# A clear of a 128 by 128 buffer behind each gate scatter on GpSimd

## The diff under test

One line is added in the helper that sends a scatter. `step` sends an instruction and makes GpSimd wait on a semaphore until it is done. `zeros` is the 64 KB source of the zero fill; after the fill nothing reads it. The order in which cells are dealt out, and their pacing, are as before.

```diff
@@ def scatter(cell)
                 nc.gpsimd.indirect_dma_start(out=gate_cells,
                                              out_offset=bass.IndirectOffsetOnAxis(ap=scat_idx[:, b, k:k + 1], axis=0),
                                              in_=scat_gate[:, b, k:k + 1], in_offset=None).then_inc(scattered[b], 16)
+                step(nc.gpsimd.memset(zeros[:], 0.0))
```

## What the kernel has to compute

```python
s_top, i_top = lax.top_k(scores, 16)                  # scores: tokens x 8 heads x 2 x 128 keys
cand = s_top[:, :, 0, :, None] + s_top[:, :, 1, None, :]
best, pos = lax.top_k(cand.reshape(T, 8, 256), 16)
expert_idx = jnp.take_along_axis(cand_idx, pos, axis=-1)
gates = jax.nn.softmax(best, axis=-1)
act = gelu(einsum('td,tkd->tk', h, expert_u[expert_idx]))
out = einsum('tk,tkd->td', act * gates, expert_v[expert_idx])
```

## Baseline

| what | value |
|---|---|
| time, median of 3 | 1825.4 us (1821.79 to 1831.04) |
| profiled execution: its own time | 1834.44 us |
| its span | 1832.7 us |
| granted TensorE clock, mean | 0.991 |
| TensorE (PE) busy | 1786.2 us, 97% |
| VectorE (DVE) busy | 1259.2 us, 69% |
| GpSimd (POOL) busy | 1031.9 us, 56% |
| ScalarE (ACT) busy | 747.5 us, 41% |
| chain that ended last | PE 90% |

### One profiled run, no edit

How to read it: one execution, slowest core, us unless ns; L and a number is a source line. 1 busy time by engine, 2 the same in 40 slices (tenths; PEclk the granted TensorE clock), 3 DMA queues, 4 the chain that set the end, 5 groups by cost and what they waited for, 6 DMA issues and landing times.

```text
span 1832.7 us, 25762 instructions
## 1 busy us (share of the span) xinstructions
PE 1786.2 (97%) x9402; PEld 1513.0 (83%) x9402; DVE 1259.2 (69%) x2436; ACT 747.5 (41%) x1257; POOL 1031.9 (56%) x771
## 2 busy tenths in 40 slices
PE   9999999999999999999899999998999999999998
PEld 6777778887988888888799999897888878888886
DVE  5334262113588999898677777772598988888886
ACT  5734463222243333323365565553443333333331
POOL 6531424353252557777766677665588867777410
PEclk9999999999999999999899999999999999999999
DMA  5764633235132344444244454445999999999971
GB/s 191 253 217 137 200 111 103 81 106 181 58 116 76 127 152 131 149 141 153 90 159 139 145 168 139 141 152 191 338 369 373 391 371 387 366 362 371 371 273 69
DMA packets 189967, 368.69 MB, mean 201 GB/s; under 512 B 27905, under 2 KB 109953, under 8 KB 189714
## 3 DMA queue, kind: packets, MB, share of 16 engines
q1 hardware_dynamic: 101216, 209.74, 33.9%
q10 hardware_dynamic: 53810, 89.90, 13.8%
q0 software_dynamic: 34816, 67.41, 10.1%
HBM read 305.96 MB, written 61.01 MB: 200 GB/s over the span
## 4 chain that ended last, share of the span: by engine, by line
PE 90%; ACT 3%; another core or an unknown queue 2%; DVE 2%; DMA 2%; issue 1%; ACTq 0%; SPq 0%; DVEq 0%
PE bank L563 23%; PE bank L567 23%; PE bank L566 23%; PE bank L930 16%; DMA x<-in_x 1%; PE bank L846 1%; PE bank L699 1%; PE bank L726 1%; DVE w_lo L1810 1%; PE bank L712 0%; PE bank L770 0%; DMA xT_raw<-in_xT 0%; ACT kept L1313 0%; ACT act_out_a L1318 0%
## 5 line engine op out<-in xcount | busy, mean ns | idle before, releaser
L521 POOL DMA_INDIRECT gate_scratch<-scat_gate,scat_idx x384 | 443.5, 1155 | 189.5 <-issue 89.2
L471 POOL TENSOR_TENSOR w_lo<-stage,w_hi 128x1024 fp32r<-128x1024 f32 (+1 forms) x105 | 248.5, 2387 | 376.3 <-ACT w_hi L1013 340.6
L1013 ACT ACTIVATE w_hi<-stage 128x1024 fp32r<-128x1024 f32 (+1 forms) x284 | 292.3, 1042 | 216.8 <-PE bank L567 175.5
L563 PE MATMUL bank<-x_hi,w_lo 128*128 128x512 f32 (+1 forms) x864 | 336.5, 389 | 1.6 <-ACT act_out_a L1265 0.6
L567 PE MATMUL bank<-x_hi,w_hi 128*128 128x512 f32 (+1 forms) x864 | 334.5, 387 | 0.0
L566 PE MATMUL bank<-x_lo,w_hi 128*128 128x512 f32 (+1 forms) x864 | 334.5, 387 | 0.0
L563 PE MATMUL bank<-w_hi,wt_lo 128*128 128x512 f32 x768 | 300.1, 391 | 1.5 <-issue 1.2
L567 PE MATMUL bank<-w_hi,wt_hi 128*128 128x512 f32 x768 | 299.9, 390 | 1.3 <-issue 1.3
L566 PE MATMUL bank<-w_lo,wt_hi 128*128 128x512 f32 x768 | 299.7, 390 | 1.4 <-issue 1.2
L1617 DVE TENSOR_TENSOR w_lo<-stage,w_hi 128x1024 fp32r<-128x1024 f32 x178 | 217.0, 1222 | 82.4 <-ACT w_hi L1013 57.5
L508 POOL DMA_INDIRECT gat<-in_expert_v,eidx x128 | 149.4, 1167 | 122.1 <-DVE bank L1601 72.7
(11 more groups left out here) (287 smaller groups left out, 3140.5 us busy)
## 6 DMA issues: line engine op xcount, KB each, us to landing
stage<-in_expert_uT SPq DMA_DIRECT2D x128, 512.0 KB
stage<-in_expert_v SPq DMA_DIRECT2D x128, 512.0 KB
stage<-in_mix_stream SPq DMA_DIRECT2D x84, 512.0 KB
gate_scratch<-zeros SPq DMA_DIRECT2D x32, 768.0 KB, 7.3
act<-activation_scratch ACTq DMA_DIRECT2D x32, 768.0 KB
gates<-gate_scratch ACTq DMA_DIRECT2D x32, 768.0 KB
activation_scratch<-act_out_a ACTq DMA_DIRECT2D x64, 256.0 KB
activation_scratch<-act_out_b ACTq DMA_DIRECT2D x64, 256.0 KB
```

The costliest lines, as they stand in the source:

```text
L471: nc.gpsimd.tensor_tensor(w_lo[:, slot, 0:width], stage[:, slot % STAGE, 0:width], w_hi[:, slot, 0:width], ALU.subtract).then_inc(split_do ...
L521: nc.gpsimd.indirect_dma_start(out=gate_cells, out_offset=bass.IndirectOffsetOnAxis(ap=scat_idx[:, b, k:k + 1], axis=0), in_=scat_gate[:, ...
L563: ins = mm(dst, l_lo, r_hi, start=first, stop=False)
L1013: act_f(w_hi[:, slot, 0:width], stage[:, slot % STAGE, 0:width], ACT.Copy).then_inc(hi_done, 1)
```

## Forecast, written ahead of the run

GpSimd's scatter chain gates the gate loads, then ScalarE's queue and TensorE, busy 97% of the span. Clears add 134 us, 57 us (45 idle, 12 at the end) are absorbed, 1825 + 77 gives 1902 us; range 1855 to 1950 us.

## Timing with the edit

The kernel before took 1829.85 us (median of 10 runs, 1821.79 to 1840.82: the three known ahead and seven more beside the changed kernel), the changed one 1867.19 us (median of 10, 1855.13 to 1876.27): 37.3 us more, a ratio of 1.02 with a 95% interval of 1.0167 to 1.0233. The profiled execution of the changed kernel spans 1870.8 us, 38.1 us more than that of before.

The account below looks back on a forecast made before the run.

Parts of the forecast that it names:

- The cost of one clear: Behind each of 384 scatters on GpSimd, a clear and its wait add an estimated 0.35 us, 134 us in all.
- The slack: GpSimd's waits for TensorE, 66.9 us in 73 places, hold 45 us of idle time that a late GpSimd would skip.
- The 12 us of room at the end: Between the last scatter's end and ScalarE's first gate load: 14.8 us, about 12 less the landing, absorbs part of the delay.
- nothing afterwards gives the time back: After the gate loads: the other 77 us hold up ScalarE's queue, then TensorE, busy 97% of the span, and stay lost.
- The strongest way to the other side: Clear runs inside GpSimd's 0.30 us issue gap, adds 38 us, swallowed by 57 us: 1826 us; chance within 0.5% 0.07.

## Afterwards

### Why the kernel became slower, and the prediction right

The main cause: the clears make GpSimd's chain of 384 scatters end later, and the load of the first gates, and with it the value products, wait for its end. The last scatter ended 50.2 us later, the gates were asked for 36.7 us later, the execution was 38.1 us longer and the median 37.3 us. Two runs show it from both sides: with a second clear the chain ended another 140 us later and the time rose by 139 us; without the last 64 scatters, and 320 clears still in place, the time was 1807 us, no higher than the 1816 us of the kernel before with the same cut (11 us below the same kernel without it).

The prediction gave this chain, in this order (later scatters, later gate loads, ScalarE's queue, TensorE), and 1902 us in a range of 1855 to 1950. The time of 1867 lies low in it. Point by point:

- The cost of one clear was the mis-sized term. The prediction put it at 0.35 us, 134 us in all, because the scatters' mean lies 0.2 us above their shortest, and it expected a clear to meet the same traffic. It did not: 384 clears took 221 ns on average, at most 319 ns, against 210 ns when VectorE was quiet. Scatters that follow at once were spaced 1.47 us instead of 1.26 us, so a clear with its wait cost 0.21 us, 81 us in all; in a run where the wait was put off behind the next scatter the spacing was 1.35 us, so 0.12 us of that was the wait and 0.09 us the clear. Counted by busy time, 84.7 us of clears and 13.0 us more of scatters came in, 98 us where 134 were forecast. The Trainium skill, page "SBUF — State Buffer", section "Who interferes with whom", says that a VectorE instruction with two SBUF inputs contends with a GpSimd instruction that reads SBUF, not with one that only writes. The clear only writes; its median of 219 ns agrees with that half.
- The slack was right in sum, and so closely in part by luck. 45 us of GpSimd's waits for TensorE were to be skipped, and idle time before the scatters fell by 189.5 - 144.4 = 45.1 us. But the waits put down to TensorE fell by 50.4 us and those with no known releaser by 13.8 us, while the issue gaps grew by 13.7 us and the waits for landings by 5.6 us. Most of the slack lay in the product stage (the 64 paired score tiles): the chain came to it 36.5 us late (cell 155 at 940.0 us instead of 903.5 us), and the 216 clears in it, 45 us at 0.21 us each, made it only 13 us later still. The 12 us of room at the end were to be used up: 14.8 us shrank to 1.25 us, 13.5 us. The whole sum, 98 - 45 - 13.5 = 39 us, less 3 us by which the first scatter started earlier, is 36 us; the gate loads came 36.7 us later.
- That nothing afterwards gives the time back was right: from the gate loads to the end it took 548 us before and 550 us after.
- Not foreseen was that TensorE would reach the waiting point some 33 us earlier than before, 29 us of it in the product stage. It changed nothing in the time: the chain set the end, and it ran 50 us or more behind the products that pace it (its cell 155 is to wait for a product that was done at 890.4 us, and was sent at 940.0 us), so products 33 us later would not have held it. But it makes TensorE's wait 70 us and not 37. A reader who takes the wait for the price of the change is wrong by a factor of two.
- The strongest way to the other side, a clear that hides in the issue gap, was half true: the gap shrank by 0.13 us where the clear was not waited for at once. The wait took that back.

Why the product stage was shorter is only partly settled. In eight profiled executions it took 323 to 335 us in the four kernels whose scatters there are at least 1.47 us apart, and 338 to 385 us in the four with 1.26 or 1.35 us. In the worst stretch, beside an unbroken row of scatters 1.26 us apart in the kernel with clears in the early part only, TensorE took 15.9 us for a product that takes 1.6 us in the median, VectorE waited 15.7 and 18.7 us, and the core's traffic fell to 0 GB/s because nothing more was asked for. Each number is of one execution, the two groups lie only 3 us apart, and the times of the kernels without the last 64 scatters (1807 with clears, 1816 us without) do not separate. Whether the dense rows slow TensorE, and how, was not shown.

### What to carry to other kernels

A side engine's chain has two prices: what it adds per step, and the slack that it has before something waits for its end. Sum its idle waits and the room at the end first, and charge only what is left; after the slack is gone every further step is paid in full: a second clear behind each scatter made the chain end 140 us later and the kernel 139 us longer. And read the cost of a change from when the gate opens, not from how long the waiting engine waited, because that engine may have come early.

### What the runs showed of the hardware

- A dense row of tiny indirect writes went with a standstill of TensorE. Each scatter writes 128 cells of 4 bytes. Beside 28 of them in a row, 1.26 us apart, TensorE took 15.9 us for twelve matmuls (median 1.6 us), with up to 2.4 us between two of them that no wait explains; what waits for its products stood still, and the core moved 0 to 1 GB/s for 30 us because no load or store was asked for. In a row 1.47 to 1.96 us apart TensorE was busy throughout, with 158 to 160 GB/s. The spacing alone does not bring the standstill about: at the end of the chain of the kernel before, nine scatters 1.26 us apart ran beside 336 GB/s and a fully busy TensorE (1254 to 1264 us). What slowed TensorE, no run shows.
- A clear between two scatters hid part of the next one's issue gap (0.30 to 0.17 us), but waiting for it set the gap back to 0.28 us, and a second waited clear to 0.50 us over most of the chain. The engine was idle in those gaps; why the second made it longer was not tried.
